# Delta rule: products with the state first, queries not turned, state scaled on GpSimd

**Profile.** One profiled execution on the slowest core, in us unless ns is written; L12 is line 12 of the kernel. 1 busy time (PEld: TensorE's weight loads), 2 busy tenths in 40 slices (PEclk: granted clock), 3 DMA queues, 4 the chain that ended last, 5 costly groups with the idle time before them and its releaser, 6 DMA issues.

```text
span 3297.9 us, 53285 instructions
## 1 busy us (share of the span) xinstructions
PE 3197.4 (97%) x23670; PEld 2569.7 (78%) x23670; DVE 993.0 (30%) x1676; ACT 813.8 (25%) x1058; POOL 1017.9 (31%) x449
## 2 busy tenths in 40 slices
PE   7999999989999989999999999999999999999998
PEld 4465688644444469999997999999999999778885
DVE  2144765541211241111463311113111154331113
ACT  2042412110000042222423422224222233242223
POOL 1020355200000024343463343434433346233431
PEclk9999999999999999999999999999999999999999
DMA  7541000249999942222221222222222222122221
GB/s 316 195 128 52 26 3 2 113 166 428 428 429 429 428 161 103 77 103 71 77 78 52 77 78 103 78 84 83 103 78 97 77 78 77 52 77 102 77 90 45
DMA packets 37745, 438.49 MB, mean 133 GB/s; under 512 B 5910, under 2 KB 6678, under 8 KB 11542
## 3 DMA queue, kind: packets, MB, share of 16 engines
q1 hardware_dynamic: 36088, 433.94, 33.4%
q10 hardware_dynamic: 1444, 1.36, 0.2%
HBM read 432.41 MB, written 2.10 MB: 132 GB/s over the span
## 4 chain that ended last, share of the span: by engine, by line
PE 60%; DVE 2%; ACT 1%; POOL 1%; DVEq 0%; issue 0%; ACTq 0%
PE PS L2343 42%; PE PS L2340 10%; PE PS L2582 2%; PE PS L2352 2%; PE PS L2154 1%; PE PS L2616 1%; PE PS L2600 1%; PE PS L2160 1%; DVE high L2214 1%; POOL w_lo L2330 1%; DVEq L2252 0%; ACT w_hi L2325 0%; PE PS L2577 0%; DVE low L2242 0%; PE PS L2625 0%
## 5 line engine op out<-in xcount | busy, mean ns | idle before, releaser
L2330 POOL TENSOR_TENSOR w_lo<-low,w_hi 128x2048 fp32r<-128x2048 f32 (+2 forms) x168 | 737.8, 4392 | 1663.5 <-ACT w_hi L2325 1663.1
L2343 PE MATMUL PS<-h_hi,w_hi 128*128 128x264 f32 x2736 | 560.6, 286 | 3.5 <-DVE h_lo L2923 3.4
L2343 PE MATMUL PS<-h_lo,w_hi 128*128 128x264 f32 x2736 | 558.4, 285 | 0.0
L2343 PE MATMUL PS<-h_hi,w_lo 128*128 128x264 f32 x2736 | 557.7, 285 | 0.0
L2343 PEld LDWEIGHTS PS<-h_hi,w_hi 128*128 128x128 f32 x2736 | 425.5, 188 | 9.0 <-issue 8.3
L2325 ACT ACTIVATE w_hi<-low 128x2048 fp32r<-128x2048 f32 (+2 forms) x168 | 306.8, 1826 | 493.6 <-PE PS L2343 397.4
L2343 PEld LDWEIGHTS PS<-h_lo,w_hi 128*128 128x128 f32 x2736 | 424.4, 188 | 0.0
L2343 PEld LDWEIGHTS PS<-h_hi,w_lo 128*128 128x128 f32 x2736 | 424.1, 189 | 0.0
L2452 DVE TENSOR_TENSOR low<-low,PS 128x528 f32<-128x528 f32 (+1 forms) x84 | 58.8, 700 | 778.1 <-PE PS L2343 575.8
L1795 PE MATMUL PS<-arena 128*64 128x512 f32 x1024 | 223.1, 593 | 0.4 <-DMA arena<-wts_dram 0.4
L2343 PE MATMUL PS<-g_hi,w_hi 128*128 128x264 f32 (+1 forms) x1056 | 221.8, 291 | 1.6 <-POOL w_lo L2330 1.6
(11 more groups left out here) (393 smaller groups left out, 4457.5 us busy)
## 6 DMA issues: line engine op xcount, KB each, us to landing
arena<-wts_dram SPq DMA_DIRECT2D x108, 2048.0 KB, 18.2
low<-wts_dram SPq DMA_DIRECT2D x70, 2048.0 KB, 7.8
arena<-wmod_dram SPq DMA_DIRECT2D x9, 2048.0 KB, 8.6
low<-wts_dram SPq DMA_DIRECT2D x12, 1536.0 KB, 6.4
arena<-na_bias_dram SPq DMA_DIRECT2D x16, 512.0 KB, 3.8
arena<-x_dram SPq DMA_DIRECT2D x2, 2048.0 KB, 8.3
low<-wts_dram SPq DMA_DIRECT2D x2, 1024.0 KB, 5.1
out_dram<-high SPq DMA_DIRECT2D x8, 256.0 KB, 2.4
```

The lines of the kernel that those rows point to most:

```text
L2330: nc.gpsimd.tensor_tensor(lo, raw, hi.bitcast(F32), ALU.subtract).then_inc(w_l.sem, 1)
L2343: mm = nc.tensor.matmul(bank(b, h), w[wi], halves(x[xi])[:, h, :], start=(first and i == 0), stop=(last and i == 2))
```

**Timings so far.**

| What | Before |
|---|---|
| median time of 3 runs | 3303.19 us (3301.65 to 3304.37) |
| the profiled execution: its own time, and its span | 3299.9 us, 3297.9 us |
| granted TensorE clock, mean | 0.992 |
| busy over the span: PE, DVE, ACT, POOL | 97%, 30%, 25%, 31% |
| fifth step: start of its first product (L1302), start of its tail (L1345) | 546.87 us, 573.78 us |
| one state update instruction on DVE (L1466), four for each direction | 0.34 us |
| scaling a 128x512 tile by a column per head on POOL (L1268, mean) | 1.04 us |
| first inverse, turned, on DVE (L963, four instructions, at 574.22 us) | 3.45 us |
| copy of a 128x512 tile from PSUM on ACT (L1399, mean) | 0.597 us |
| output projection on PE after the last step (L1382, 32 records) | 13.9 us |

**Task.**

```python
def chunk_gated_delta(q, k, v, g, beta, s0):
    q = q * (dk ** -0.5)
    ...
    gcum = jnp.cumsum(g, axis=-1)
    decay = jnp.exp(jnp.where(incl, gcum[..., :, None] - gcum[..., None, :], -jnp.inf))
    kb = k * beta[..., None]
    lower = jnp.where(strict, jnp.einsum('bhnid,bhnjd->bhnij', kb, k) * decay, 0.0)
    tinv = lax.linalg.triangular_solve(eye + lower, ...)
    u = tinv @ (v * beta[..., None])
    w = tinv @ (kb * jnp.exp(gcum)[..., None])
    attn = jnp.where(incl, jnp.einsum('bhnid,bhnjd->bhnij', q, k) * decay, 0.0)
    q_dec = q * jnp.exp(gcum)[..., None]
    k_dec = k * jnp.exp(gcum[..., -1:] - gcum)[..., None]
    g_last = jnp.exp(gcum[..., -1])

    def step(S, inp):
        qd, kd, ui, wi, ai, gl = inp
        v_new = ui - wi @ S
        o = qd @ S + ai @ v_new
        S = S * gl[..., None, None] + jnp.einsum('bhcd,bhce->bhde', kd, v_new)
        return S, o
```

**Change tried.** Before, W = X (b K) is formed and then multiplied by the state S. After, K S is formed first, behind level 1, scaled by a column on ScalarE and added to the scaled values on GpSimd, and one product with the inverse gives the new values. The same is done for the queries: Q S is formed at the start of the tail and scaled on ScalarE on its way out, and it is added to the output on GpSimd (in the last step on VectorE). Queries are neither scaled beforehand nor turned. K times Q moves into level 6. The next step's work on TensorE moves one level later, and the product of keys and decay on VectorE (`lower`) moves from the end of level 4 to the middle of level 5. The state update is split: GpSimd scales the state, VectorE adds.

```diff
+    def obank(d, s):
+        return 4 * d + (3 if s + 1 < NT else 1)
...
+    def state_keys(pe, s):
+        for d in range(2):
+            t = ORDER[d][s]
+            pe.wait_ge(s_sb[d], s)
+            if s >= 3:
+                pe.wait_ge(o_cp[d], s - 2)
+            for h in range(HG):
+                last = nc.tensor.matmul(PS[:, 4 * d + 3, h * P:(h + 1) * P], kT[:, h, t * P:(t + 1) * P], B[d]["St"][:, h, :], start=True, stop=True)
+            last.then_inc(ks_ps[d], 1)
+
     def decay(pe, s):
         for d in range(2):
+            if s >= 2:
+                pe.wait_ge(ks_sb[d], s - 1)
             pe.wait_ge(g_sb[d], s + 1)
             nc.tensor.matmul(PS[:, dbank(d, s), :], C[INC[d]], B[d]["GD"].rearrange("p h d -> p (h d)"), start=True, stop=True).then_inc(d_ps[d], 1)
...
+            def output_added(s):
+                for d in range(2):
+                    b, o = B[d], heads(o_at[ORDER[d][s] - TCT])
+                    pool.wait_ge(o_cp[d], s - 1)
+                    pool.wait_ge(qs_sb[d], s - 1)
+                    nc.gpsimd.tensor_tensor(o, o, b["kbe"], ALU.add)
+                    if s >= 4:
+                        nc.gpsimd.drain()
+                        nc.gpsimd.tensor_tensor(o, o, b["GD"], ALU.add)
+                    nc.gpsimd.drain().then_inc(o_add[d], 1)
+
             pool.wait_ge(pre_ready, 1)
             for s in range(NT):
+                if s >= 3:
+                    output_added(s - 1)
                 if s + 1 < NT:
                     spread_decay(pool, s + 1)
                 for d in range(2):
@@ -1266,20 +1295,32 @@
                     if s:
                         pool.wait_ge(ds_ps[d], s)
                     nc.gpsimd.tensor_tensor(b["vb"], heads(vtok[:, t, :]), spread(beta[:, t, d * HG:d * HG + HG], P), ALU.mult)
-                    nc.gpsimd.tensor_tensor(b["kbe"], heads(ktok[:, t, :]), spread(col(nbe, d, t), P), ALU.mult)
-                    nc.gpsimd.tensor_tensor(b["kd"], heads(ktok[:, t, :]), spread(col(ed, d, t), P), ALU.mult)
-                    if latent(d, s):
-                        nc.gpsimd.tensor_tensor(b["qv"], heads(qtok[:, t - TCT, :]), spread(col(eg, d, t), P), ALU.mult)
+                    if s + 1 < NT:
+                        nc.gpsimd.tensor_tensor(b["kd"], heads(ktok[:, t, :]), spread(col(ed, d, t), P), ALU.mult)
                     nc.gpsimd.drain().then_inc(k_sb[d], 1)
+                for d in range(2):
+                    b = B[d]
+                    if s:
+                        pool.wait_ge(ks_sb[d], s)
+                        nc.gpsimd.tensor_tensor(b["vb"], b["vb"], b["kbe"], ALU.add)
+                    nc.gpsimd.drain().then_inc(r_sb[d], 1)
                 if s + 1 < NT:
                     mask_decay(pool, s + 1)
                     first_inverse(pool, s + 1)
+                if 0 < s < NT - 1:
+                    for d in range(2):
+                        b, t = B[d], ORDER[d][s]
+                        if latent(d, s):
+                            pool.wait_ge(qs_ps[d], s - 1)
+                        else:
+                            pool.wait_ge(ks_ps[d], s)
+                        nc.gpsimd.tensor_tensor(b["St"], b["St"], spread(col(gl, d, t), P), ALU.mult).then_inc(sg_sb[d], 1)
...
-                pool.wait_ge(o_add[d], FORD.index(t) // 2 + 1)
+                pool.wait_ge(o_add[d], FORD.index(t) // 2 + 3)
...
-                                pe.wait_ge((o_cp if s <= 4 else o_add)[d], s - 2 if s <= 4 else s - 4)
+                                pe.wait_ge(qs_sb[d], s - 2)
...
+                    for d in range(2):
+                        t, q = ORDER[d][s], 4 * d
+                        if lev == NS and latent(d, s):
+                            for h in range(HG):
+                                last = nc.tensor.matmul(PS[:, q + 1, h * P:(h + 1) * P], kT[:, h, t * P:(t + 1) * P],
+                                                        qT[:, h, (t - TCT) * P:(t - TCT + 1) * P], start=True, stop=True)
+                            last.then_inc(qk_ps[d], 1)
...
+                    if lev == 1 and s:
+                        state_keys(pe, s)
                     if s + 1 < NT:
-                        if lev == 1:
+                        if lev == 2:
                             decay(pe, s + 1)
-                        elif lev == 2:
+                        elif lev == 3:
                             decay_turned(pe, s + 1)
-                        elif lev == 3:
+                        elif lev == 4:
                             key_products(pe, s + 1)
                         elif lev == 5:
                             turn_lower(pe, s + 1)
                 for d in range(2):
                     t, b, q = ORDER[d][s], B[d], 4 * d
-                    pe.wait_ge(xt_sb[d], NS * s + NS)
-                    pe.wait_ge(k_sb[d], s + 1)
-                    for h in range(HG):
-                        last = nc.tensor.matmul(PS[:, q, h * P:(h + 1) * P], b["kbe"][:, h, :], b["XT"][:, h, :], start=True, stop=True)
                     if latent(d, s):
                         for h in range(HG):
-                            nc.tensor.matmul(PS[:, q + 1, h * P:(h + 1) * P], kT[:, h, t * P:(t + 1) * P],
-                                             qT[:, h, (t - TCT) * P:(t - TCT + 1) * P], start=True, stop=True)
-                            last = nc.tensor.transpose(PS[:, q + 2, h * P:(h + 1) * P], b["qv"][:, h, :], C["ident"])
-                    last.then_inc(w_ps[d], 1)
+                            last = nc.tensor.matmul(PS[:, q, h * P:(h + 1) * P], qT[:, h, (t - TCT) * P:(t - TCT + 1) * P], b["St"][:, h, :],
+                                                    start=True, stop=True)
+                        last.then_inc(qs_ps[d], 1)
                 for d in range(2):
                     b, q = B[d], 4 * d
-                    pe.wait_ge(w_sb[d], s + 1)
+                    pe.wait_ge(xt_sb[d], NS * s + NS)
+                    pe.wait_ge(r_sb[d], s + 1)
                     if s + 1 < NT:
                         pe.wait_ge(lt_sb[d], s + 2)
+                    elif s:
+                        pe.wait_ge(ks_sb[d], s)
                     for h in range(HG):
-                        dst = PS[:, q + 3, h * P:(h + 1) * P]
-                        last = nc.tensor.matmul(dst, b["XT"][:, h, :], b["vb"][:, h, :], start=True, stop=(s == 0))
-                        if s:
-                            last = nc.tensor.matmul(dst, b["DE"][:, h, :], b["St"][:, h, :], start=False, stop=True)
+                        last = nc.tensor.matmul(PS[:, q + 3, h * P:(h + 1) * P], b["XT"][:, h, :], b["vb"][:, h, :], start=True, stop=True)
                     last.then_inc(vn_ps[d], 1)
                 for d in range(2):
                     b, q = B[d], 4 * d
                     pe.wait_ge(vn_sb[d], s + 1)
                     if latent(d, s):
                         pe.wait_ge(at_sb[d], s - 1)
+                    if s + 1 < NT:
+                        pe.wait_ge(k_sb[d], s + 1)
                         for h in range(HG):
-                            dst = PS[:, q, h * P:(h + 1) * P]
-                            nc.tensor.matmul(dst, b["GD"][:, h, :], b["St"][:, h, :], start=True, stop=False)
-                            last = nc.tensor.matmul(dst, b[f"AT{s % 2}"][:, h, :], b["qv"][:, h, :], start=False, stop=True)
+                            last = nc.tensor.matmul(PS[:, q + 1, h * P:(h + 1) * P], b["kd"][:, h, :], b["qv"][:, h, :], start=True, stop=True)
+                        last.then_inc(ds_ps[d], 1)
+                for d in range(2):
+                    b = B[d]
+                    if latent(d, s):
+                        for h in range(HG):
+                            last = nc.tensor.matmul(PS[:, obank(d, s), h * P:(h + 1) * P], b[f"AT{s % 2}"][:, h, :], b["qv"][:, h, :],
+                                                    start=True, stop=True)
                         last.then_inc(o_ps[d], 1)
-                    for h in range(HG if s + 1 < NT else 0):
-                        last = nc.tensor.matmul(PS[:, q + 1, h * P:(h + 1) * P], b["kd"][:, h, :], b["qv"][:, h, :], start=True, stop=True)
-                    if s + 1 < NT:
-                        last.then_inc(ds_ps[d], 1)
...
+                for d in range(2 if s else 0):
+                    t, b = ORDER[d][s], B[d]
+                    act.wait_ge(ks_ps[d], s)
+                    if s >= 3:
+                        act.wait_ge(o_add[d], s - 2)
+                    for h in range(HG):
+                        nc.scalar.activation(b["kbe"][:, h, :], PS[:, 4 * d + 3, h * P:(h + 1) * P], ACT.Copy, scale=col(nbe, d, t)[:, h:h + 1])
+                    nc.scalar.drain().then_inc(ks_sb[d], 1)
                 if s + 1 < NT:
                     prepare(act, s + 1)
                 for d in range(2):
-                    b, q = B[d], 4 * d
-                    act.wait_ge(w_ps[d], s + 1)
-                    if s + 1 < NT:
```

(67 more changed lines are left out.)

**Predicted.** The prediction took TensorE to set the pace in the delta block. It summed 4 x 2.7 + 1.8 + 5 x 0.7, less 1.5, to about 14.5 us saved, giving 3289 us, range 3281 to 3298.

**Effect.** The edit hardly moved the run time (-0.43%).

The kernel after takes 3287.05 us (median of 5 runs, 3285.78 to 3289.18). The kernel before, in five runs beside it, took 3301.65 us (3297.57 to 3304.37). The ratio is 0.9957 with a 95% interval of 0.9943 to 0.9972: 14.6 us, or 0.4%, faster.

A forecast was written before the change was run, and what follows sets the result against it.

The forecast's parts named there:

- 2.7 us for this term: Latent tail on TensorE: products and transposes fall from 13.3 to 10.7 us, removing 2.7 us in each of four latent steps.
- 0.7 us for moving VectorE's key product: Before level 5: VectorE's product kept TensorE idle 1.12 us; moved, most is hidden, about 0.7 us in each of five steps.
- The 0.3 us a step counted for copying the new values: Tail: the new values have less work behind which to be copied, a cost of 0.3 us a step.
- I count no wait: Start of next step: GpSimd has inverse and state ready about when the update's product is, so no wait was counted.
- the 1.8 us for a context step: Context step's tail: only W goes, removing 1.8 us of TensorE's work; the sum counts it once.
- VectorE's work hides nearly all of the gain: First step: VectorE's work for the next inverse hides nearly all of the gain.
- one more addition at its end: Last step: it ends in one more addition, part of the 1.5 us subtracted from the gains.
- The forecast slower way: Each step: GpSimd's chain 3 us late, eight ScalarE evictions delay decay products, giving 3307 us; chance of slower 0.05.

**Why the prediction came true, and where its terms were wrong.**

**The main cause of the outcome is less work on TensorE.** In a steady latent step TensorE has almost no gaps, and the change takes away the four W products and four transposes of each direction. With that amount of work put back and thrown away, with no copy behind it and no wait that held TensorE, a steady step went from 36.15 to 38.81 us, 2.66 us of the 4.34 us that the change had gained, and the whole kernel from 3287.05 to 3297.58 us. The forecast had 2.7 us for this term, from the rows' 0.89 us a product group. The rival, that the gain is a shorter chain through ScalarE, does not hold for it.

**The rest of the steady step's gain, by the two traces.** These five terms close the account, -4.34 us:

| Term | us |
|---|---|
| W, its product with the state, and the transposes gone from the stretch that begins with level 6 | -4.45 |
| keys times state, added behind level 1 | +2.08 |
| VectorE's key product moved, level 5 | -1.01 |
| first masks no longer behind the state update, level 1 | -0.62 |
| keys times queries fill the wait in level 6 | -0.34 |

The product of keys and state costs 2.08 us behind a level (5.20 against 3.12 us for a level with nothing behind it), not the 1.78 us that two products of 0.89 us give. So the products alone come to a net -2.37 us in the full change, where the forecast had -2.7. The forecast had 0.7 us for moving VectorE's key product. Moved alone, on the kernel before, it shortened level 5 by 1.05 us, of which 0.36 came back in level 6, a net 0.69. In the full change that wait is filled by keys times queries, so all of it counts. The 0.62 us of level 1 was missed. With the state updated by VectorE alone (36.14 us) or with the output products first again (36.14 us) it stayed gained, so it takes either of the two, and the split of the update is not by itself a source of steady gain. The 0.3 us a step counted for copying the new values did not appear where a state update follows: its products follow without a gap. It did appear in the last step, as one wait of 0.89 us.

**The step that failed is "I count no wait", and with it the 1.8 us for a context step.** The forecast had worked this out for a steady latent step: GpSimd's scaling of the state would be ready about when TensorE's product is. There it holds, GpSimd being done at 573.19 us and VectorE's addition starting at 574.34. But in a latent step 3.6 us of query and output products lengthen the tail and hide VectorE's work, and the two context steps have none. There VectorE's work on the next inverse and the state came after TensorE was ready, and the first levels of steps 2 and 3 took 7.76 and 7.69 us instead of 5.20, 5.0 us lost. For the first step the forecast had said that VectorE's work hides nearly all of the gain, and rightly: its tail became 1.50 us shorter, and the wait behind it was 2.61 us. For the second it counted the full 1.8 us and no wait, and a wait of 2.54 us came behind it. Step 2 itself became 0.62 us longer than before.

About 2.9 of the 5.0 us is GpSimd running beside two additions of VectorE, which then took 2.28 us instead of 0.76: at the end of step 1 because TensorE's earlier finish released GpSimd earlier, at the end of step 2 with GpSimd's new work, the scaling of the state. With GpSimd's work moved away from them, the levels shortened by 1.52 and 1.38 us and the kernel took 3283.23 us. The remaining 2.1 us is the rest of VectorE's chain. That chain is not all VectorE's own work either: its four products for the next inverse still took 3.1 us there, beside GpSimd, where four at their fastest (0.42 us) would take 1.7.

**The last step** was charged for one more addition at its end. It gained 2.62 us, and from the start of the output projection to the transposes behind it passed 13.7 us before and after, so that addition is not on the path. What was on the path is a gap that the change made, where the forecast had spread the cost of copying the new values over all steps: the last output products wait for the new values of both directions to be copied, 0.89 us. With each direction's output product directly behind its own new values, the last step took 27.28 us instead of 28.34, in one run.

**Why the total fitted.** The block gained 15.4 us where the forecast summed 14.5, and that it fits so closely is in part luck. Steps 4 and 5 gained 4.3 us each where it had 3.1, and the first step gained 2.57 us where it had expected little beyond the 0.7 of VectorE's key product. The waits at the start of steps 2 and 3, 5.0 us, took most of this back. The measured 14.6 us lie between the 15.4 of the block and the 12.6 by which the two profiled executions differ, whose remainder is TensorE's clock outside the block. The forecast slower way, GpSimd and eight ScalarE evictions holding up the decay products, did not come: the evictions take 1.14 us for four heads and finish at 546.7 us, before the decay products start at 548.29, and GpSimd was not late in a steady step.

**What to carry to other kernels.**

Where an engine has no gaps, count its work: work put back with nothing hanging on it gives the price, here 2.66 us for a count of 2.7. Then look for the steps that are not the steady one, since a tail that gets shorter uncovers what ran beside it, first of all where that tail was short already. When an engine is released sooner, ask what the one that waits for it will then run beside: GpSimd's meetings with VectorE cost 2.9 us here, and one wait and one moved loop gave it back. And when products of two chains are put into separate passes, look at the last step, where nothing follows that could fill the wait for the second chain.

**What the runs showed of the hardware.**

**Instructions of VectorE and GpSimd held each other up.** An addition of VectorE with both inputs in SBUF, 128x256 in float32, takes 0.42 us. Two of them took 2.28 us while GpSimd ran products on SBUF (1.2 us each there, 1.04 us where VectorE ran nothing of this kind), and 0.76 us when those were kept away. The addition with one input in PSUM (L1519) was not slowed: its eight instructions take 0.679 to 0.690 us, though GpSimd runs a product (L874) beside those at 467.1 us and nothing beside those at 574.34. VectorE's 64x256 products of the next inverse, again with both inputs in SBUF, were slowed: their fastest is 0.42 us and their median 0.86 us, beside GpSimd.

Which of the two lost went with a few nanoseconds, as far as five executions show. At the end of step 2 a 64x256 product of GpSimd starts just ahead of VectorE's. In two executions it was 3 and 4 ns ahead, and GpSimd's took 1.00 us and VectorE's 0.42. In three others it was 6 to 10 ns ahead, and they took 0.72 and 0.99 us.

The Trainium skill, page SBUF — State Buffer, section Who interferes with whom, says that a VectorE instruction with two SBUF inputs contends with a GpSimd instruction that reads SBUF, that one with at most one SBUF input, outside the 2-port modes, does not, and that the port pair they share is an exclusive lock. The trace agrees with the first two by the numbers above. Whether the slower instruction stood still or only ran more slowly, its duration does not tell.

**TensorE's clock dipped in the same stretch of several executions.** The stretches of one execution (that with the removed work put back), columns: busy us of PE, PEld, DVE, ACT, POOL, granted clock, DMA share, GB/s:

```profile
460.00:462.00 2.00, 1.70 (x21) 1.56 (x21) 1.59 (x5) 0.00 (x0) 1.59 (x3) 0.99 0.00 0
462.00:464.00 2.00, 2.00 (x12) 2.00 (x11) 1.97 (x3) 0.00 (x0) 1.72 (x3) 0.50 0.00 0
464.00:466.00 2.00, 2.00 (x14) 2.00 (x14) 1.91 (x4) 0.60 (x1) 2.00 (x3) 0.66 0.00 0
```

In four of the seven traces, not in those of the kernels before and after and of the run in which GpSimd's work was moved away from VectorE's additions, the granted clock fell from 1.00 (2.4 GHz) to 0.50 (1.2 GHz) for some 3 us between 459 and 474 us. It cost about 1.6 us here, 1.8 us with `lower` moved alone, and 1.4 and 1.6 us in the runs with the state updated by VectorE alone and with the outputs first. In the last two TensorE had stood for 4.78 and 3.44 us just before. In the first two it had no wait over 0.63 us in the 8 us before, and in the kernel after, where it had stood for over 2.6 us, the clock stayed at 1.00. What sets it off there is left open. It blurs times by more than some of the differences read above, which is why those are taken from the steps of the traces.
